# The order of expert groups in the last four rounds of a mixture of experts: the quad ahead of its three pairs

### What is the reference?

```python
def moe_ffn(u, w_router, b_router, w_eg, w_eu, w_ed, w_sg, w_su, w_sd):
    ...
    scores = jax.nn.sigmoid(jnp.matmul(h, w_router, preferred_element_type=jnp.float32))
    _, top_e = lax.top_k(scores + b_router.astype(jnp.float32), TOP_K)      # TOP_K = 8 of 64
    top_s = jnp.take_along_axis(scores, top_e, axis=-1)
    top_w = top_s / jnp.sum(top_s, axis=-1, keepdims=True) * ROUTED_SCALE
    ...
    def expert_block(args):
        tok, e = args
        xb = h[tok]
        return (jax.nn.silu(xb @ w_eg[e]) * (xb @ w_eu[e])) @ w_ed[e]        # 1024 -> 256 -> 1024
    ...
    shared = (jax.nn.silu(h @ w_sg) * (h @ w_su)) @ w_sd
    return (routed + shared).reshape(B, S, D)

def reference(...):
    ...
    for layer in range(DEPTH):                                              # DEPTH = 2
        ...                                                                 # attention, h = h + g_m * mix
        u = modulate(rmsnorm(h, norm_ffn[layer]), sh_f, sc_f)
        h = h + g_f[:, None, :] * moe_ffn(u, ...)
```

### What was edited?

Group 0 and 1 and the eight groups of the first four rounds stay. In each of the last four rounds the quad now comes ahead of the pairs instead of behind them. Pairs 0 to 8 fill three rounds, and the last round has two pairs, since there are eleven in all. Both layers use the same list. The products, the bytes and the size of the ring are unchanged.

```diff
     for i in range(4):
         out += [quads[i], lone[i]]
     for i in range(4):
-        out += pairs[3 * i:3 * i + 3] + [quads[4 + i]]
+        out += [quads[4 + i]] + pairs[3 * i:3 * i + 3]
     return out
```

### Where does the old version spend its time?

The page is one execution under the profiler, slowest core; times in us unless marked ns, Lnnn a source line. Parts: engine busy times, 40 slices in busy tenths (PEclk is TensorE's granted clock), DMA queues, the critical chain, the costliest instruction groups (busy, mean ns, idle before and its releaser), DMA issues.

```text
span 1408.4 us, 20042 instructions
## 1 busy us (share of the span) xinstructions
PE 1347.2 (96%) x8003; PEld 784.6 (56%) x8003; DVE 431.7 (31%) x970; ACT 267.6 (19%) x530; POOL 31.1 (2%) x79
## 2 busy tenths in 40 slices
PE   6999999999999999999899999699999999999997
PEld 2887875456444444444388788454654444444442
DVE  1799672111111111111373793731111111111111
ACT  2212531111011111111223462221100111111100
POOL 4000000001000000000000000000010000000000
PEclk9999999999999999999999999799999999999999
DMA  9999567999999999999999300769999999999996
GB/s 376 392 421 420 229 262 294 384 421 363 422 420 421 421 421 421 422 420 421 419 419 421 152 1 6 301 252 385 422 361 422 421 420 422 420 422 420 420 422 283
DMA packets 71742, 512.80 MB, mean 364 GB/s; under 512 B 8256, under 2 KB 8448, under 8 KB 9696
## 3 DMA queue, kind: packets, MB, share of 16 engines
q1 hardware_dynamic: 70560, 509.64, 87.7%
q0 software_dynamic: 800, 1.25, 0.4%
q10 hardware_dynamic: 288, 0.61, 0.1%
HBM read 510.41 MB, written 1.05 MB: 363 GB/s over the span
## 4 chain that ended last, share of the span: by engine, by line
PE 81%; DVE 10%; DMA 5%; ACT 2%; issue 1%; SPq 0%; DVEq 0%; ACTq 0%
PE PS L972 24%; PE PS L962 13%; PE PS L980 12%; PE PS L996 11%; PE PS L551 6%; DVE ring L600 5%; DMA ring<-in_w_exp 4%; PE PS L722 2%; PE PS L1008 2%; DMA ring<-in_w_ada_units 1%; PE PS L530 1%; PE PS L1829 1%; PE PS L1017 1%; PE PS L677 1%; PE PS L701 1%
## 5 line engine op out<-in xcount | busy, mean ns | idle before, releaser
L972 PE MATMUL PS<-ring,scratch 128*32 128x512 f32 (+2 forms) x2176 | 353.7, 593 | 6.7 <-DMA ring<-in_w_exp 5.3
L972 PEld LDWEIGHTS PS<-ring,scratch 128*32 128x32 f32 (+2 forms) x2176 | 111.0, 122 | 242.3 <-issue 240.6
L1326 DVE TENSOR_TENSOR scratch<-PS,gate_row 128x512 f32<-128x512 f32 x100 | 69.2, 692 | 462.2 <-PE PS L980 462.2
L962 PEld LDWEIGHTS PS<-scratch,u 128*128 128x128 f32 x1600 | 183.0, 192 | 38.7 <-issue 36.8
L962 PE MATMUL PS<-scratch,u 128*128 128x128 f32 x1600 | 192.5, 278 | 1.4 <-ACT scratch L1190 1.4
L980 PE MATMUL PS<-ring,scratch 128*32 128x512 f32 (+2 forms) x1088 | 182.2, 596 | 3.1 <-DMA ring<-in_w_exp 1.8
L996 PE MATMUL PS<-scratch 128*128 128x512 f32 x384 | 172.7, 592 | 0.0
L551 PE MATMUL PS<-ring,uT 128*128 128x256 f32 x672 | 148.0, 380 | 0.2 <-ACT uT L509 0.2
L1198 ACT ACTIVATE scratch<-PS 128x256 f32<-128x256 f32 x50 | 19.2, 384 | 672.9 <-PE PS L972 672.9
L551 PEld LDWEIGHTS PS<-ring,uT 128*128 128x128 f32 x672 | 126.5, 190 | 18.3 <-issue 1.7
L1314 DVE TENSOR_TENSOR scratch<-scratch,PS 128x256 f32<-128x256 f32 x50 | 21.1, 422 | 329.7 <-ACT scratch L1198 329.7
(11 more groups left out here) (338 smaller groups left out, 872.4 us busy)
## 6 DMA issues: line engine op xcount, KB each, us to landing
ring<-in_w_exp SPq DMA_DIRECT2D x384, 1024.0 KB, 16.3
ring<-in_w_ada_columns SPq DMA_DIRECT2D x48, 1024.0 KB, 24.0
ring<-in_w_in_a_units SPq DMA_DIRECT2D x12, 1024.0 KB, 26.4
ring<-in_w_ada_units SPq DMA_DIRECT2D x8, 1024.0 KB, 15.8
ring<-in_w_cmp_units SPq DMA_DIRECT2D x8, 1024.0 KB, 23.8
ring<-in_w_sh_units SPq DMA_DIRECT2D x6, 1024.0 KB, 13.5
ring<-in_w_kv_b_units SPq DMA_DIRECT2D x6, 1024.0 KB, 22.2
ring<-in_w_o_a_units SPq DMA_DIRECT2D x4, 1024.0 KB, 22.5
```

The source lines that it names most:

```text
L962: mm = pe_.matmul(PS[:, bank, i * w:(i + 1) * w], u[:, t, k * P:(k + 1) * P], hot[:, t, :], start=(t == 0), stop=(t == NT - 1))
L972: mm = pe_.matmul(PS[places, GU, :], x[:, kk, places], gate_and_up, start=(kk == 0), stop=(kk == KC - 1))
L1326: dve.tensor_tensor(y_rows[:, half * 512:(half + 1) * 512], PS[:, Y0 + half, :], gate_row[:, half * 512:(half + 1) * 512], ALU.mult).then_ ...
```

### How fast was the old version?

| what | value |
|---|---|
| time, median of 3 runs | 1420.99 us (1416.82 to 1421.17) |
| the profiled execution's own time | 1410.14 us |
| its span | 1408.4 us |
| PE busy | 1347.2 us (96%) |
| DVE busy, ACT busy | 431.7 us (31%), 267.6 us (19%) |
| DMA | 512.80 MB, mean 364 GB/s |
| idle of PE ahead of L972, put down to weights | 5.3 us of 6.7 us, both layers |
| idle of PE ahead of L980, put down to weights | 1.8 us of 3.1 us, both layers |

### Faster or slower?

Slower: a run takes 0.81% more time than it did.

The changed kernel takes 1424.91 us in the median of 20 runs, and the kernel before 1416.57 us beside it. The ratio over the compared runs is 1.0081, with a 95% interval of 1.0059 to 1.0104: slower, by less than 1%. It is not the quotient of the two medians (1.0059). One run of the changed kernel took 4651.53 us in a slow state and is not among the compared ones; the other 19 took 1420.72 to 1441.71 us, and the 20 of the kernel before 1407.41 to 1421.41 us. The profiled execution of the changed kernel took 1421.35 us, its span is 1419.6 us, 11.2 us more than the 1408.4 us before.

What follows compares the result with a forecast made beforehand. TensorE and DMA were both taken as at their limit, transfers slightly tighter; 5.5 us later in each layer made 11 us, perhaps only 5.5, on about 1421 us. Predicted 1431.5 us, range 1424.5 to 1436.5.

Steps and rivals of the forecast that it cites:

- The rate of the transfers as the tighter limit: Expert stage, 1240 to 1300 us: TensorE and DMA both at their limit, transfers slightly tighter at 421 GB/s, 2.49 us a unit.
- The second halves of the last quad arrive 16 units ahead of the end: Layer 1's end: 4 down units and 12 of two pairs follow, so these halves are complete at 1396.7 - 16 x 2.49 = 1356.9 us.
- From there 14.75 us to the next group, then 18.15 us for a pair, then 24.1 us for the last group and the end: Layer 1 behind the last quad's second halves: TensorE's remaining work ends at 1413.9 us, 5.5 us later than before.
- the middle term: Layer 1's end: 18.15 us of TensorE's time for the pair behind the last quad.
- TensorE waits at all four quads: Last four rounds: each quad ahead of its pairs finds 9.6 us less lead; pairs at the end can't give the loss back.
- The delay of layer 0 stays in full: Behind layer 0, 96 products take 20.96 us without weight waits, so its 5.5 us stay, unless greater lead helps the key/value stage.
- the predicted 11: Both layers' expert stages: 5.5 us later each, 11 us in all, perhaps only 5.5.
- The absolute time: Whole changed kernel: 1431.5 us, range 1424.5 to 1436.5; slower 0.88, same 0.08, faster 0.04.
- The waits at the old end are saved: Both layers' ends: if no quad waits, the two waits at each end (layer 1: 2.73 and 1.05 us) go, 7.6 us.
- The other side of the prediction: Moved quads: lead larger than reckoned, no quad waits, time 1421 - 7.6 = 1413.4 us; faster was given 0.04.

### Why was the prediction right in its direction and size, and where a step missed?

**The main cause.** In the expert stage the weights come in at the highest rate that this kernel reaches, 421 GB/s, and a layer's last weights arrive at the same moment in either order: in layer 1 the transfers end 468.7 us after the layer's first expert product in the old order, 468.6 us in the new one. The old order had its heaviest group last, a quad of four experts with 12 units of weights (a unit is one transfer of 1.049 MB; a pair of experts has 6), so TensorE had almost nothing left to do when the weights ended: 14.0 us to the end of the span. With the quad ahead of its pairs the quad waits for weights that come no sooner, and the products of two pairs stand behind it: 20.9 us, 6.9 us more. Layer 0 shows the same, 7.3 us more. With the transfers of the quads halved in layer 1, so that DMA is no limit there, the layer takes 475.2 us in the new order and 475.4 us in the old one: the whole difference of 6.8 us hangs on the transfers, and none of it on other work that the order moves.

**The rate of the transfers as the tighter limit: right.** The prediction read it from one stretch (TensorE busy for 60 of 60 us, 421 GB/s; three pairs and a quad bring 30 units, 74.7 us of transfer, for 72.6 us of TensorE's work). It is what the profile shows almost up to the end of both layers, and the halved transfers confirm it. The Trainium skill, "DMA: Bandwidth & Descriptors", section "Where 436 GB/s comes from", gives a ceiling of 435.2 GB/s for the ports into SBUF and calls a measured 425 GB/s near it; the 421 to 422 GB/s of this trace agree. The same section names about 358 GB/s, one core's share of the HBM, as the binding limit between HBM and SBUF; this kernel runs on one core alone and held 421 GB/s from HBM, and the measurement decides.

**The second halves of the last quad arrive 16 units ahead of the end: right.** The prediction counted back 16 transfers of 2.49 us from the last weights and put the second halves at 1356.9 us. Layer 1 as a whole began 4.4 us later, which makes it 1361.3 us. The products on them started at 1361.3 us: the quad's 64 gate and up products start at 1357.66 us and take 7.30 us, the second 32 of them 3.64 us. They had hardly to wait: in the kernel before 64 such products took 7.07 us.

**From there 14.75 us to the next group, then 18.15 us for a pair, then 24.1 us for the last group and the end: the middle term was too small.** The first took 14.9 us, the last 23.7 us. But the pair right behind the quad took 19.7 us (1376.22 to 1395.90 us), since its own second halves came late: TensorE stood for 1.31 us in it. Eight units lie between the quad's second halves and the pair's (4 down, 4 first and second halves), 8 x 2.49 = 19.9 us of transfer, while TensorE needs only 14.9 + 3.65 = 18.6 us to get there. The prediction counted the arrival at the quad only, and not at the group behind it; so it said 5.5 us a layer where 7.3 and 6.8 us were measured.

**TensorE waits at all four quads: right in kind, wrong in place.** The prediction had each moved quad find 9.6 us less lead, so that TensorE waits at all four; its own count gives the last one only 6.4 us less, as that quad moves ahead of two pairs and not three (two groups of 18.15 us against 12 units of 2.49 us). In layer 1 the waits for weights sum to 8.8 us, where they were 3.8 us. Most are in the pair behind a quad (1.31, 2.59, 1.31 and 1.31 us), only 2.04 and 0.26 us in two of the quads. All of them but the last pair's:

```profile
1136.24 3.64 PE L972 MATMUL PS<-ring,scratch 128*32 128x512 f32 x32 [2.04 <-DMA ring<-in_w_exp]
1156.10 3.65 PE L972 MATMUL PS<-ring,scratch 128*64 128x512 f32 x16 [1.31 <-DMA ring<-in_w_exp]
1231.90 3.65 PE L972 MATMUL PS<-ring,scratch 128*64 128x512 f32 x16 [2.59 <-DMA ring<-in_w_exp]
1286.80 3.64 PE L972 MATMUL PS<-ring,scratch 128*32 128x512 f32 x32 [0.26 <-DMA ring<-in_w_exp]
1306.67 3.65 PE L972 MATMUL PS<-ring,scratch 128*64 128x512 f32 x16 [1.31 <-DMA ring<-in_w_exp]
```

The listed waits are not the whole loss. Measured against the same order with halved transfers, layer 1 lost 486.3 - 475.2 = 11.1 us in the new order and 479.4 - 475.4 = 4.0 us in the old one.

**The delay of layer 0 stays in full: not in this execution, 2.9 us came back.** Layer 0 ended 7.3 us later, and the 96 products behind it, from which the prediction took that the delay stays, started 7.3 us later too (709.26 against 701.96 us) and took the same 20.96 us. But layer 1 began only 4.4 us later. TensorE was granted its full clock for more of the stage between: 0.96 in the mean, against 0.95 in the kernel before. In two of the other changed kernels, where the mean clock of this stage was 0.95 as before, it was 1.5 us longer than before, so no run shows the order itself giving time back there. The two layers together were 3.1 us longer than the predicted 11, and the stage between, at its higher mean clock, took 2.9 us off, so that 11.2 us are seen in the span: part of that agreement is luck, two errors of opposite sign.

**The absolute time.** 1431.5 us were predicted and 1424.91 us measured. Of the 6.6 us between, 4.4 are the starting point: the prediction added to 1420.99 us, the median of three runs, and the kernel before took 1416.57 us in the median of 20. The predicted step was 10.5 us; the medians differ by 8.3 us, the ratio 1.0081 makes it 11.5 us.

**The waits at the old end are saved: right, but they count only once.** The other side of the prediction was that no quad would wait and 7.6 us would be gained (twice layer 1's 3.78 us; layer 0 had 2.62 + 0.79 = 3.41 us, so it is 7.2 us). With three of the four rounds changed and the old order kept in the last one, the last quad did not wait any more, and each layer was still 5.2 and 4.8 us longer, since the time lost at the earlier quads was larger than the saved 3.8 us. With the last round alone changed, the layers were 7.8 and 6.9 us longer. The costs of the parts don't add up (5.2 + 7.8 us against 7.3 us for all): time that TensorE loses early lets weights pile up, and the later quads then wait less. What counts is the largest delay that any group's last weights force on what is still to be done behind them.

### What carries over to other kernels?

Where one engine consumes groups of equal work but unequal bytes, and the bytes come at their top rate throughout, the last arrival is fixed by the sum of the bytes, and the time is the largest sum, over all groups, of that group's arrival and the work still behind it. In layer 1 of the changed kernel this sum is 1361.3 + 14.9 + 18.15 + 23.7 = 1418.1 us for the second halves of the last quad, and, with the pair's own second halves arriving 8 units later at 1381.2 us and 14.5 us of that pair left, 1381.2 + 14.5 + 23.7 = 1419.4 us for those; 1419.6 us were measured. So put the groups with the most bytes per unit of work where the least work stands behind them, and compute arrivals for the group right behind the heavy one as well. To find out whether an order costs by itself or through its transfers, halve the transfers and leave the products as they are: here a difference of 6.8 us became one of 0.2 us.

### What did the runs show of the hardware that was not expected?

**A wait of TensorE can cost more than its length.** In the changed kernel, TensorE waited 2.01 us at a quad of layer 0 and then took 5.34 us for 32 products that take 3.64 us otherwise. The row of these products and the windows around them (the granted clock is the third number from the end):

```profile
424.22 5.34 PE L972 MATMUL PS<-ring,scratch 128*32 128x512 f32 x32 [2.01 <-DMA ring<-in_w_exp]
...
420.00:424.00 4.00, 2.21 (x24) 0.40 (x15) 0.00 (x0) 0.00 (x0) 0.00 (x0) 1.00 1.01 418
424.00:428.00 4.00, 3.78 (x24) 1.31 (x28) 0.00 (x0) 0.00 (x0) 0.00 (x0) 0.66 1.02 424
428.00:432.00 4.00, 4.00 (x34) 2.78 (x27) 0.76 (x2) 0.80 (x2) 0.00 (x0) 0.92 1.01 420
```

The mean granted clock is 0.66 in the window after the wait. It is not so after every wait: in the kernel before, 2.62 and 2.73 us were followed by 3.64 us, and in layer 1 of the changed kernel 2.04 us too; with the last round alone changed, waits of 2.74 and 4.61 us were both followed by 5.34 us. The Trainium skill, "TensorE: Matmul & The Clock Gate", Part 1, says that the clock has the two levels 1.2 and 2.4 GHz and follows how busy TensorE was of late; a mean of 0.66 between half and full fits that. In the changed kernel this loss seems to have been no loss in the end, since later groups waited for their weights anyway: layer 1, where no products were slowed, grew by 6.8 us, and layer 0 by 7.3 us with 0.4 us less to save at its old end.

**The same clock goes with the length of the stretch between the layers.** The whole stretch first, and two windows in it, which lie 7.0 and 4.0 us later in the changed kernel, about as far as the work moved (7.3 and 4.4 us). In the kernel before

```profile
694.92:925.65 230.73, 209.73 (x1349) 171.95 (x1348) 151.68 (x369) 92.49 (x199) 2.08 (x3) 0.95 0.53 215
...
805.00:810.00 5.00, 5.00 (x36) 4.27 (x34) 3.26 (x10) 2.74 (x6) 0.00 (x0) 0.70 0.00 0
...
908.00:913.00 5.00, 5.00 (x19) 2.86 (x20) 2.20 (x4) 2.20 (x4) 0.00 (x0) 0.76 0.01 3
```

and in the changed one

```profile
702.23:930.09 227.86, 206.84 (x1350) 169.81 (x1348) 151.63 (x369) 92.32 (x199) 2.08 (x3) 0.96 0.51 204
...
812.00:817.00 5.00, 5.00 (x45) 4.16 (x44) 4.59 (x13) 3.88 (x10) 0.00 (x0) 1.00 0.01 2
...
912.00:917.00 5.00, 5.00 (x24) 3.43 (x23) 3.03 (x5) 3.21 (x5) 0.00 (x0) 0.86 0.12 41
```

The router's 16 products (L530) took 4.80 us before and 3.60 us after. The same code between the layers took 227.9 to 237.2 us over the seven executions that were profiled, a spread of more than the effect of the change on one layer. The mean granted clock of the stretch was 0.93 where it took 237.2 us, 0.95 where it took 230.7, 232.2 and 232.3 us, and 0.96 where it took 227.9, 229.3 and 230.2 us. Why the clock fell in one execution and not in another was not tried. For a change of less than 1%, stretches that don't contain such places are the better measure.
